# A two-layer decoder trunk on one core: value tiles, gate products, output tiles and one root in a new order

## The chip, the cores and the metric

The kernel runs on one core of one Trainium2 chip. The metric is device time in microseconds (us); the kernel before took 1231.44 us (median of 3 runs, 1231.26 to 1232.09).

## The reference, cut to what matters

320 tokens (256 of one prompt, 8 samples of 8) pass two layers of width 1024. All numbers are 32-bit floats.

- Layer 0: one input projection feeds differential attention (4 heads, two softmax maps each; samples also read a paged cache) and a convolution branch (gated unit, causal depthwise convolution of width 31, layer norm, swish). Attention is normalised by the root of its mean square, both halves are joined and go through an output projection.
- Layer 1: retention with 4 heads. Per head: q and k (256 wide, rotated), v (512 wide), gate g (512 wide); scores with a decay, a state carried from the first prompt chunk to the second, one stored state per sample; group norm, multiplied by swish(g), output projection.
- After each mixer `x = LN(alpha*x + mixer(x))`, then a mixture of 16 experts with a router shared by the layers: softmax, the best group of four, the best two in it; then `x = LN(alpha*x + moe(x))`.

## The kernel before, in words

Tokens are three tiles of 128, 128 and 64 rows (tile 2 holds the samples). TensorE (PE) works through a list written out by hand; VectorE (DVE), ScalarE (ACT), GpSimd (POOL) and the DMA queue on SyncE (SP) each have their own list, and semaphores join them. Every engine runs its list strictly in order, so an instruction that waits holds up all that stand behind it. The eight PSUM banks are handed out by a plan: `plan(name, bank)` gives each product a bank and a turn, `claim` makes PE wait until the product that had the bank before was read, `await_full` and `await_read` wait for a product and for its reading. Weight blocks of 2 MB go through six ring slots; a block is loaded when the last product from its slot is done (`last_job`), and `w_arrived` makes PE wait for it.

The stages in order of time:

1. Layer 0's mixer, to about 205 us. At its end PE runs the last sample attention (`values_sample(3)`, L1970 to L1985), turns the normalised attention (L2011) and the convolution (L2018), and multiplies by the output weights: product `("out0", n, t)` is column half n of tile t. PE takes both tiles of half 0, then both tiles of half 1 (L2030), then turns the samples' attention (L2036), then two split products for tile 2 (`split_sum`, L1859). ACT in this stretch runs, in order: `exp_sample(3)` (L1022), three Silu of the convolution (L1054), `turned_ws(3)`, the DMAs of the norm's scale and shift (`load_norm`), eight Square sums over attention (L1061), the root `rs_att` (L1064), then copies of turned tiles.
2. Norm and router of layer 0. `residual` (L1149) adds the products to x on DVE; after column half 1 of a tile, `tile_norm` (L1137) normalises it. In between it waits for `root`, the square root that ACT takes of the tile's variance. `turn_x` (L1801) makes PE transpose each tile once it is normalised, ACT copies the result to xT, and `logits(t)` (L1670) multiplies tile t by the router weights. Here `turn_x` is called so that PE runs the transposes of tile 0, tile 1, logits 0, tile 2, logits 1, logits 2.
3. Experts of layer 0, about 260 to 505 us: chunks of 64 rows, three sets of ring slots for the expert weights.
4. Norm after the experts, tile by tile on DVE, then `turn_x(("xT1",), 3)`: three sets of transposes. On ACT the root of tile t+1 stands ahead of the copies of tile t.
5. Layer 1's mixer, four heads of some 74 us each. A head on PE: four q and k products (L1821), the samples' v (L1859), v of tile 0 (L2076), (from head 1 on) the turned output of the head before, scores (L2109), turned keys `kd` (L2116, L2121), gate product 0, first state products `S1` (L2132), `o` of tile 0, then `sample_pair(0)`, v of tile 1, `sample_pair(1)`, gate 1, `sample_pair(2)`, `o` of tile 1 (L2150, L2154), second state products `S2` (L2159), gate 2, `sample_pair(3)`, gate 3. A `sample_pair` is eight products into the samples' output (L2086) and eight new-state products (L2097) in banks 2, 3, 4 and 6; `S2` has banks 2 and 3 in between. DVE adds the new states to the stored ones (L1624), takes the norm statistics of `o` (L1639 to L1645) and then reads `S2` (L1648), in this order. POOL masks the samples' keys (`kdm`, L828) for the sample pairs.
6. Layer 1's output projection: half 0 of tiles 0 and 1 (L2175), half 0 of tile 2 (L1859), then the same for half 1; norm, router, experts, final norm as in layer 0.

Of the kernel before, what the change touches and what calls it, by code (L numbers as in the profile page):

```python
# [23 lines left out]
P = 128  # L24
# [47 lines left out]
OUT0_ORDER = [(0, 0), (0, 1), (1, 0), (1, 1), (0, 2), (1, 2)]  # L72
# [107 lines left out]
def build(nc, a, o):  # L180

    with ExitStack() as ctx:
# [131 lines left out]
        def plan_mixer_c():  # L314
            for h in range(H):
# [3 lines left out]
                plan(("v", h, 2), 0)  # L319
                plan(("v", h, 0), 1)  # L320
# [3 lines left out]
                for name, b in ((("sc", h), 5), (("kd", h, 0), 0), (("kd", h, 1), 2), (("gg", h, 0), 6),  # L324
                                (("S1", h, 0), 3), (("S1", h, 1), 4), (("o", h, 0), 1), (("o", h, 2), 5), (("v", h, 1), 0),
                                (("gg", h, 1), 7), (("o", h, 1), 0), (("gg", h, 2), 7), (("gg", h, 3), 7)):
                    plan(name, b)
# [74 lines left out]
        for h in range(H):  # L402
            last_job[1, 3 * h] = ("qk", h, 1, 1)
            last_job[1, 3 * h + 1] = ("v", h, 1)
            last_job[1, 3 * h + 2] = ("gg", h, 3)
# [458 lines left out]
        def experts_act(act, l):  # L864
            Q = L[l]
            root(act, 2 * l, 0)
# [75 lines left out]
        def _(act):  # L942
# [137 lines left out]
            act.activation(rs_ao, ss_ao, ACT.Sqrt, bias=epsc[:, 0:1], scale=1.0 / DV_A).then_inc(S["att_std"], 1)  # L1080
            for i in range(2):
# [20 lines left out]
            for h in range(H):  # L1102
# [4 lines left out]

                await_full(act, ("v", h, 2))
# [4 lines left out]
                values(0)  # L1113
# [7 lines left out]
                values(1)  # L1121
# [27 lines left out]
        def residual(dve, link, name, k, lngb, order):  # L1149

            for some in order:
                for n, t in some:
                    z = SZ[t]
                    j = name + (n, t)
                    await_full(dve, j)
                    xs = x[0:z, t, n * 512:n * 512 + 512]
                    if t < 2:
                        dve.scalar_tensor_tensor(xs, xs, ALPHA, bank(j), ALU.mult, ALU.add).then_inc(read(j), 1)
                    else:
                        link(dve.scalar_tensor_tensor(xs, xs, ALPHA, bank(j)[HALF[0], :], ALU.mult, ALU.add))  # L1160
                        dve.tensor_tensor(xs, xs, bank(j)[HALF[1], :], ALU.add).then_inc(read(j), 1)
                    await_read(dve, j)
                    link(dve.bn_stats(stat[0:z, t, n, :], xs))
                    if n == 1:
                        tile_norm(dve, link, k, lngb, t)
# [215 lines left out]
        def _(dve):  # L1381
# [184 lines left out]
            residual(dve, link, ("out0",), 0, A["lngb"], [OUT0_ORDER])  # L1566
# [95 lines left out]
            residual(dve, link, ("out1",), 2, C["lngb"], [[(n, t) for t in range(3)] for n in range(2)])  # L1662
# [3 lines left out]
        def experts_pe(pe, l, turn_x):  # L1666
# [15 lines left out]
            turn_x(("xTm", l), 6 * l, after=lambda t: logits(t - 1) if t else None)  # L1682
# [117 lines left out]
        def _(pe):  # L1800
            def turn_x(name, done=None, after=None):  # L1801


                for t in range(3):
                    if done is not None:
# [218 lines left out]
            for n in range(2):  # L2024
                w_arrived(pe, 0, 5 + n)
                for t in range(2):
# [17 lines left out]


            turn_x(("xT1",), 3)
            for t in range(3):
                for i in range(2):
                    await_read(pe, ("xT1", t, i))

# [12 lines left out]
            for h in range(H):  # L2063
# [8 lines left out]
                def values(t):  # L2072
                    j = ("v", h, t)
                    claim(pe, j)
                    for k in range(KD):
                        ins = pe.matmul(bank(j), xT[:, k, cols_a(t)], w_block(1, 3 * h + 1)[:, k, :], start=k == 0, stop=k == KD - 1)  # L2076
                    ins.then_inc(full(j), 1)

# [19 lines left out]

                split_sum(("v", h, 2), xT, lambda k: w_block(1, 3 * h + 1)[:, k, :], KD)
                values(0)  # L2100
                if h:
                    turn_out(h - 1)

                pe.wait_ge(S["qk_rot"], 4 * h + 4)
# [20 lines left out]
                feature_major(("gg", h, 0), w, 0)  # L2125
# [17 lines left out]
                values(1)  # L2143
                sample_pair(1)
                feature_major(("gg", h, 1), w, P)
# [14 lines left out]
                feature_major(("gg", h, 2), w, 2 * P)  # L2160
# [5 lines left out]
            for n in range(2):  # L2166
                for r in range(2):
                    w_arrived(pe, 1, 12 + 2 * n + r)
                for t in range(2):
# [6 lines left out]
                    ins.then_inc(full(j), 1)  # L2176
                split_sum(("out1", n, 2), gT, lambda k: w_block(1, 12 + 2 * n + k // KD)[:, k % KD, :], 2 * KD)
# [30 lines left out]
```

## Time and profile before

| what | value |
|---|---|
| median of 3 runs | 1231.44 us |
| the profiled execution's own time | 1231.35 us |
| its span, first to last instruction | 1229.3 us |
| PE busy | 1041.1 us, 85% of the span |
| DVE, ACT, POOL busy | 425.8, 183.6, 146.7 us |
| mean granted TensorE clock | 0.915 of full speed |
| chain that ended last | PE 66%, DMA 19%, DVE 8% |

The profile is of one execution, and times in it count from the span's start. A row of the timeline gives start, length, engine, line, operation and tile; in square brackets stands how long the engine had been idle before it and what ended that. The clock is a share of 2.4 GHz.

### The profile page before, as it was taken

Reading aid. Unit: us, or ns where it says so; the run is one execution under the profiler, and the core shown is the slowest. Engines: PE = TensorE matmul, PEld = TensorE weight load, DVE = VectorE, ACT = ScalarE, POOL = GpSimd, SP = SyncE. Lnnn points to the kernel's source line nnn. Section 1 sums busy time; section 2 is a strip of 40 time slices with the busy share of each in tenths; the row PEclk is TensorE's granted clock in tenths of the full one; section 3 lists DMA queues with packets and bytes.
Section 4 is the critical chain, followed back from the end, with each engine's and each line's share of the span. In section 5 each row is a group of like instructions: output and inputs, shape, how many; then the busy total and the mean of one; then the engine's idle time right before and its main releaser. Section 6 shows DMA issues by size and latency. Waiting matters only on the chain.

```text
span 1229.3 us, 13787 instructions
## 1 busy us (share of the span) xinstructions
PE 1041.1 (85%) x4580; PEld 487.4 (40%) x4581; DVE 425.8 (35%) x959; ACT 183.6 (15%) x374; POOL 146.7 (12%) x254
## 2 busy tenths in 40 slices
PE   5999879459998999479999999998991899899880
PEld 4644544423332333154554655544451333333320
DVE  1998644621111111343524434351235111111116
ACT  1013340111111111111211112110010111111110
POOL 1012100120110010011303122020002101100100
PEclk9999889569998999779999999998985999999995
DMA  9713372928999999872837628269331689999934
GB/s 333 278 53 118 104 283 108 380 76 325 418 422 421 421 423 391 284 257 102 301 127 257 239 91 337 69 237 386 156 150 69 248 325 422 421 422 423 422 145 132
DMA packets 81935, 325.03 MB, mean 264 GB/s; under 512 B 8679, under 2 KB 17575, under 8 KB 73557
## 3 DMA queue, kind: packets, MB, share of 16 engines
q1 hardware_dynamic: 59469, 259.69, 53.7%
q0 software_dynamic: 16800, 47.96, 10.8%
q10 hardware_dynamic: 5616, 16.71, 4.1%
q8 instruction: 32, 0.52, 0.2%
q14 instruction: 18, 0.15, 0.0%
HBM read 301.04 MB, written 35.23 MB: 274 GB/s over the span
## 4 chain that ended last, share of the span: by engine, by line
PE 66%; DMA 19%; DVE 8%; issue 2%; SPq 2%; ACT 2%; POOL 1%; ACTq 0%; POOLq 0%; DVEq 0%
PE ps L1821 15%; PE ps L1736 14%; DMA scratch<-in_w_e_up_dram 9%; PE ps L1760 6%; DMA ring<-in_w_e_down_dram 6%; PE ps L2175 5%; PE ps L2076 5%; PE ps L1867 4%; PE ps L1859 2%; PE ps L2030 2%; SPq L554 2%; PE ps L2097 1%; DMA ring<-in_w_in_a_dram 1%; PE ps L2086 1%; PE ps L1679 1%
## 5 line engine op out<-in xcount | busy, mean ns | idle before, releaser
L1736 PE MATMUL ps<-ring,scratch 128*64 128x512 f32 x768 | 179.2, 621 | 17.2 <-DMA ring<-in_w_e_up_dram 11.2
L1821 PE MATMUL ps<-xT,ring 128*128 128x320 f32 x640 | 180.2, 441 | 1.5 <-ACT xT L861 0.8
L1821 PEld LDWEIGHTS ps<-xT,ring 128*128 128x128 f32 x640 | 122.5, 193 | 59.9 <-issue 12.0
L1344 DVE SCALAR_TENSOR_TENSOR scratch<-scratch,ps 64x512 f32<-64x512 f32 x38 | 28.4, 747 | 323.7 <-ACT scratch L887 323.7
L1736 PE MATMUL ps<-scratch 128*64 128x512 f32 x448 | 103.0, 614 | 10.8 <-DMA scratch<-in_w_e_up_dram 9.5
L1736 PEld LDWEIGHTS ps<-ring,scratch 128*64 128x64 f32 x768 | 55.8, 143 | 122.5 <-issue 109.9
L1760 PE MATMUL ps<-ring,scratch 128*64 128x512 f32 x384 | 87.1, 595 | 6.9 <-DMA ring<-in_w_e_down_dram 5.2
L1439 DVE SCALAR_TENSOR_TENSOR scratch<-scratch 128x256 f32<-128x256 f32 x240 | 74.8, 389 | 0.4 <-DVE scratch L1420 0.2
L887 ACT ACTIVATE scratch<-ps 64x512 f32<-64x512 f32 x38 | 22.4, 590 | 284.7 <-PE ps L1736 284.7
L1736 PEld LDWEIGHTS ps<-scratch 128*64 128x64 f32 x448 | 32.2, 141 | 70.8 <-issue 60.2
L2175 PE MATMUL ps<-ring,scratch 128*128 128x512 f32 x128 | 58.2, 617 | 0.8 <-issue 0.8
L1350 DVE COPY scratch<-ps 64x512 f32<-64x512 f32 x38 | 26.1, 688 | 93.7 <-PE ps L1760 93.7
L1722 PE MATMUL ps<-gen_sb,scratch 128*128 128x128 f32 x160 | 24.8, 301 | 39.7 <-DMA scratch<-x_rows,scratch 39.7
L2076 PE MATMUL ps<-ring,xT 128*128 128x512 f32 x128 | 57.1, 599 | 0.0
L1812 PE MATMUL ps<-gen_sb,x 128*128 128x128 f32 (+1 forms) x96 | 16.6, 341 | 40.7 <-DVE x L1147 27.3
L1760 PE MATMUL ps<-scratch 128*64 128x512 f32 x224 | 50.8, 595 | 0.0
L1760 PEld LDWEIGHTS ps<-ring,scratch 128*64 128x64 f32 x384 | 26.7, 137 | 56.3 <-issue 49.8
L1867 PE MATMUL ps<-ring,xT 128*128 128x512 f32 (+1 forms) x112 | 48.7, 593 | 0.0
L728 POOL DMA_INDIRECT y_rows<-scratch x20 | 20.3, 1013 | 223.6 <-DVE scratch L1350 223.6
L1722 PEld LDWEIGHTS ps<-gen_sb,scratch 128*128 128x128 f32 x160 | 20.6, 196 | 54.5 <-issue 54.5
L896 ACT ACTIVATE scratch<-ps 64x512 f32<-64x512 f32 x38 | 22.5, 591 | 119.5 <-PE ps L1760 119.5
L2175 PEld LDWEIGHTS ps<-ring,scratch 128*128 128x128 f32 x128 | 25.2, 199 | 33.1 <-issue 33.1
(342 smaller groups left out, 1044.6 us busy)
## 6 DMA issues: line engine op xcount, KB each, us to landing
ring<-in_w_e_gate_dram SPq DMA_DIRECT2D x22, 2048.0 KB, 19.8
ring<-in_w_e_up_dram SPq DMA_DIRECT2D x22, 2048.0 KB, 25.0
ring<-in_w_e_down_dram SPq DMA_DIRECT2D x22, 2048.0 KB, 29.4
scratch<-in_w_e_gate_dram SPq DMA_DIRECT2D x10, 2048.0 KB, 23.2
scratch<-in_w_e_up_dram SPq DMA_DIRECT2D x10, 2048.0 KB, 28.0
scratch<-in_w_e_down_dram SPq DMA_DIRECT2D x10, 2048.0 KB, 34.2
ring<-in_w_in_c_dram SPq DMA_DIRECT2D x8, 2048.0 KB, 11.9
ring<-in_w_in_a_dram SPq DMA_DIRECT2D x5, 2048.0 KB, 21.6
```

The costliest lines, as they stand in the source:

```text
L554: sp.dma_start(e_slot(3 * some + j), src).then_inc(gu_landed[l][some], 16)
L1344: dve.scalar_tensor_tensor(hid[HALF[hf], :], sg[HALF[hf], :], tabf[HALF[hf], bass.ds(i, 1), 2], ps[HALF[hf], B_GU + hf, :], ALU.mult, ALU. ...
L1350: dve.tensor_copy(yb[HALF[hf], 512:1024], ps[HALF[1 - hf], B_Y + hf, :]).then_inc(Q[f"yd_done{hf}"], 1)
L1439: ins = dve.scalar_tensor_tensor(out, ext, cwT[:, c, j:j + 1], out, ALU.mult, ALU.add)
L1722: ins = pe.transpose(ps[:, B_TR + k // 4, k % 4 * P:k % 4 * P + P], rows_of[:, k, :], ident)
L1736: ins = pe.matmul(ps[HALF[hf if j else 1 - hf], B_GU + hf, :], xgT[:, k, HALF[hf]], e_slot(3 * n + j)[:, k * D_FF:(k + 1) * D_FF], start=k ...
L1760: ins = pe.matmul(ps[HALF[1 - hf if n else hf], B_Y + hf, :], hidT[:, hf, j, :], e_slot(3 * s + 2)[:, j * D + n * 512:j * D + n * 512 + 51 ...
L1821: ins = pe.matmul(bank(j)[:, 0:TOK], w[:, k, k0:k0 + P], xT[:, k, :], start=k == 0, stop=k == KD - 1)
L1859: ins = pe.matmul(bank(j)[HALF[k % 2], :], lhsT[:, k, cols_a(2)], weights(k), start=k < 2, stop=k >= chunks - 2)
L1867: ins = pe.matmul(bank(j)[0:SZ[t], :], xT[:, k, cols_a(t)], w_block(0, 2 + n)[:, k, :], start=k == 0, stop=k == KD - 1)
L2076: ins = pe.matmul(bank(j), xT[:, k, cols_a(t)], w_block(1, 3 * h + 1)[:, k, :], start=k == 0, stop=k == KD - 1)
L2175: ins = pe.matmul(bank(j)[0:SZ[t], :], gT[:, r * KD + k, cols_a(t)], w[:, k, :], start=r + k == 0, stop=r + k == KD)
```

## The change

- ACT, end of layer 0's mixer: the eight Square sums stand ahead of `exp_sample(3)`, the root `rs_att` right behind it, then `turned_ws(3)`, the three Silu and `load_norm`.
- Output projections of both layers go by tile: both halves of tile 0, both of tile 1, then tile 2's split products. `residual` follows the same order. In layer 1 PE waits for all four weight blocks ahead of the first product.
- `root(act, 0, 0)` stands ahead of the copies of the samples' turned attention.
- Router of both layers: `turn_x` takes logits(t-1) ahead of the transposes of tile t (`ahead`), no longer behind them.
- `turn_x(("xT1",), 3)` takes head 0's v of tile t right behind the transposes of tile t; the roots of this norm stand right ahead of the copies of their own tile. The bank plan and ACT's copies of v in head 0 follow.
- Head 0: gate product 0 stands ahead of the scores, gate 1 where v of tile 1 stood, gate 2 where gate 1 stood, and nothing between `S2` and `sample_pair(3)`. Heads 1 to 3 keep their order.

```diff
-OUT0_ORDER = [(0, 0), (0, 1), (1, 0), (1, 1), (0, 2), (1, 2)]
+OUT_ORDER = [(n, t) for t in range(3) for n in range(2)]
...
+            for t in range(3):
+                plan(("v", 0, t), (1, 2, 0)[t])
...
-            root(act, 2 * l, 0)
+            if l:
+                root(act, 2 * l, 0)
...
-            exp_sample(3)
-            for t in range(3):
-                act.wait_ge(S["cn_pre"], t + 1)
-                act.activation(qkv[0:SZ[t], t, 0:512], qkv[0:SZ[t], t, 0:512], ACT.Silu).then_inc(S["cn_post"], 1)
-            turned_ws(3)
-            load_norm(act, 0, A["lngb"])
-
             for i in range(2):
                 await_read(act, ("O", i))
...
+            exp_sample(3)
             act.activation(rs_att, ss_att, ACT.Sqrt, bias=epsc[:, 0:1], scale=1.0 / DV_A).then_inc(S["att_std"], 1)
+            turned_ws(3)
+            for t in range(3):
+                act.wait_ge(S["cn_pre"], t + 1)
+                act.activation(qkv[0:SZ[t], t, 0:512], qkv[0:SZ[t], t, 0:512], ACT.Silu).then_inc(S["cn_post"], 1)
+            load_norm(act, 0, A["lngb"])
...
+            root(act, 0, 0)
             for i in range(2):
                 await_full(act, ("aoT", i))
...
-            root(act, 1, 0)
             for t in range(3):
-                if t < 2:
-                    root(act, 1, t + 1)
+                root(act, 1, t)
                 turned_x(act, ("xT1",), t)
...
-            turn_x(("xTm", l), 6 * l, after=lambda t: logits(t - 1) if t else None)
+            turn_x(("xTm", l), 6 * l, ahead=logits)
...
                 for t in range(3):
+                    if ahead and t:
+                        ahead(t - 1)
...
-                for t in range(2):
+            for t in range(2):
+                for n in range(2):
                     j = ("out0", n, t)
...
+            def first_values(t):
+                w_arrived(pe, 1, 1)
                 for i in range(2):
                     await_read(pe, ("xT1", t, i))
+                if t < 2:
+                    values_of(0, t)
+                else:
+                    sample_values(0)
+
+            turn_x(("xT1",), 3, after=first_values)
...
+                if h == 0:
+                    w_arrived(pe, 1, 2)
+                    feature_major(("gg", 0, 0), w_block(1, 2), 0)
                 pe.wait_ge(S["qk_rot"], 4 * h + 4)
...
-                values(1)
+                if h:
+                    values_of(h, 1)
+                else:
+                    feature_major(("gg", h, 1), w, P)
                 sample_pair(1)
-                feature_major(("gg", h, 1), w, P)
+                feature_major(("gg", h, 1 if h else 2), w, P if h else 2 * P)
                 sample_pair(2)
...
-                feature_major(("gg", h, 2), w, 2 * P)
+                if h:
+                    feature_major(("gg", h, 2), w, 2 * P)
                 sample_pair(3)
...
-            for n in range(2):
-                for r in range(2):
-                    w_arrived(pe, 1, 12 + 2 * n + r)
-                for t in range(2):
+            for n in range(4):
+                w_arrived(pe, 1, 12 + n)
+            for t in range(2):
+                for n in range(2):
                     j = ("out1", n, t)
...
+            for n in range(2):
                 split_sum(("out1", n, 2), gT, lambda k: w_block(1, 12 + 2 * n + k // KD)[:, k % KD, :], 2 * KD)
```

## Rows read from the trace of the kernel before

**Rows 1.** The page, second part: transfer rate in 40 equal slices of the span.

```profile
GB/s 333 278 53 118 104 283 108 380 76 325 418 422 421 421 423 391 284 257 102 301 127 257 239 91 337 69 237 386 156 150 69 248 325 422 421 422 423 422 145 132
```

**Rows 2.** Waits of PE: line, who ended them, us in total, times, longest.

```profile
PE ps L1812 <- DVE x L1147: 27.3, 4, 16.5
```

**Rows 3.** Timeline, ACT and PE, end of layer 0's mixer.

```profile
161.50 0.51 ACT L1022 ACTIVATE scratch<-ps,scratch 128x320 f32<-128x320 f32 x1
...
165.27 0.31 ACT L1061 ACTIVATE scratch<-scratch 128x128 f32<-128x128 f32 x1
...
165.41 0.62 PE L1985 MATMUL ps<-ring,scratch 128*8 128x128 f32 x16 [1.06 <-ACT scratch L1033]
...
168.72 1.28 ACT L1064 ACT_TABLE_LOAD   x1
...
172.07 1.12 PE L2011 MATMUL ps<-gen_sb,scratch 128*128 128x128 f32 x4 [4.25 <-DVE scratch L1557]
...
177.22 27.70 PE L2030 MATMUL ps<-ring 128*128 128x512 f32 x64 [0.41 <-ACT ring L1072]
```

**Rows 4.** The page, sixth part: the norm's shift, KB each, us to landing.

```profile
scratch<-in_ln_b_dram ACTq DMA_DIRECT2D x4, 512.0 KB, 12.9
```

**Rows 5.** Timeline, PE, router of layer 0: transposes of tile 0, logits 1 and 2.

```profile
213.41 1.16 PE L1812 MATMUL ps<-gen_sb,x 128*128 128x128 f32 x8
...
220.97 5.41 PE L1679 MATMUL ps<-wr,xT 128*128 128x16 f32 x32
```

**Rows 6.** Timeline, PE and ACT, router of layer 1: transposes, copies of tile 0.

```profile
908.80 2.29 PE L1812 MATMUL ps<-gen_sb,x 128*128 128x128 f32 x16
...
910.05 0.59 ACT L861 ACTIVATE xT<-ps 128x512 f32<-128x512 f32 x1
...
914.15 1.14 PE L1812 MATMUL ps<-gen_sb,x 64*128 64x64 f32 x8 [1.37 <-DVE x L1147]
```

**Rows 7.** Groups of PE by shape, 900 to 922 us: count, busy us, mean ns.

```profile
L1679 PE MATMUL ps<-wr,xT 128*128 128x16 f32 x32 | 5.4, 316 | 0.0
...
L1679 PE MATMUL ps<-wr,xT 128*64 128x16 f32 x16 | 1.9, 269 | 0.0
```

**Rows 8.** Stretches: us, busy of PE, PEld, DVE, ACT, POOL, granted clock, DMA share, GB/s.

```profile
534.70:538.00 3.30, 3.26 (x6) 2.19 (x7) 0.00 (x0) 0.00 (x0) 0.00 (x0) 0.50 1.03 384
...
913.00:914.20 1.20, 0.05 (x1) 0.06 (x1) 1.09 (x1) 0.00 (x0) 0.00 (x0) 0.89 1.07 430
```

**Rows 9.** Loads of layer 1's first blocks, issue times and us to landing.

```profile
L548 SPq DMA_DIRECT2D ring<-in_w_in_c_dram x2: 3412/5588/7763, 477.2 to 485.0; - x2
...
DMA to landing us min/median/max: 15.5/16.1/16.8
```

**Rows 10.** Timeline, PE, DVE and POOL, norm behind the experts and head 0.

```profile
519.48 1.94 PE L1812 MATMUL ps<-gen_sb,x 128*128 128x128 f32 x8 [16.48 <-DVE x L1147]
...
534.74 19.30 PE L1821 MATMUL ps<-xT,ring 128*128 128x320 f32 x64 [0.78 <-ACT xT L861]
...
557.56 7.13 PE L2076 MATMUL ps<-ring,xT 128*128 128x512 f32 x16
...
566.85 4.58 PE L1821 MATMUL ps<-xT,ring 128*128 128x320 f32 x16
...
567.88 2.35 POOL L828 TENSOR_SCALAR scratch<-scratch 128x128 f32<-128x128 f32 x4 [40.83 <-ACT scratch L1119]
...
592.78 3.19 DVE L1624 SCALAR_TENSOR_TENSOR ring<-ring,ps 128x512 f32<-128x512 f32 x4 [3.38 <-PE ps L2097]
...
597.09 4.47 PE L1821 MATMUL ps<-xT,ring 128*128 128x320 f32 x16
...
600.05 1.51 DVE L1648 SCALAR_TENSOR_TENSOR scratch<-scratch,ps 128x512 f32<-128x512 f32 x2
...
602.48 1.14 PE L2097 MATMUL ps<-scratch 32*128 32x512 f32 x8
```

**Rows 11.** Timeline, SP: the last output block of layer 1 is asked for.

```profile
805.10 0.37 SPq L548 DMA_DIRECT2D ring<-in_w_out_c_dram  x1
```

More of the change, by code:

```diff
@@ L326, in plan_mixer_c @@
                                 (("gg", h, 1), 7), (("o", h, 1), 0), (("gg", h, 2), 7), (("gg", h, 3), 7)):
-                    plan(name, b)
+                    if name != ("v", 0, 1):
+                        plan(name, b)
                 for m in range(4):
@@ L1105, in values @@
                     act.activation(vh[0:SZ[t], t, :], bank(("v", h, t))[0:SZ[t], :], ACT.Copy).then_inc(read(("v", h, t)), 1)
+                if h == 0:
+                    values(0)
+                    values(1)
                 await_full(act, ("v", h, 2))
@@ L1120, in _ @@
                 swish_gate(h, 0)
-                values(1)
+                if h:
+                    values(1)
                 swish_gate(h, 1)
@@ L1149, in residual @@
         def residual(dve, link, name, k, lngb, order):
[L1151 to L1165, printed above, removed]
+            for n, t in order:
+                z = SZ[t]
+                j = name + (n, t)
+                await_full(dve, j)
+                xs = x[0:z, t, n * 512:n * 512 + 512]
+                if t < 2:
+                    dve.scalar_tensor_tensor(xs, xs, ALPHA, bank(j), ALU.mult, ALU.add).then_inc(read(j), 1)
+                else:
+                    link(dve.scalar_tensor_tensor(xs, xs, ALPHA, bank(j)[HALF[0], :], ALU.mult, ALU.add))
+                    dve.tensor_tensor(xs, xs, bank(j)[HALF[1], :], ALU.add).then_inc(read(j), 1)
+                await_read(dve, j)
+                link(dve.bn_stats(stat[0:z, t, n, :], xs))
+                if n == 1:
+                    tile_norm(dve, link, k, lngb, t)
         def experts_dve(dve, link, l):
@@ L1661, in _ @@
             gate_out(H - 1)
-            residual(dve, link, ("out1",), 2, C["lngb"], [[(n, t) for t in range(3)] for n in range(2)])
+            residual(dve, link, ("out1",), 2, C["lngb"], OUT_ORDER)
             experts_dve(dve, link, 1)
@@ L1800, in _, with turn_x @@
         def _(pe):
-            def turn_x(name, done=None, after=None):
+            def turn_x(name, done=None, after=None, ahead=None):
                 for t in range(3):
+                    if ahead and t:
+                        ahead(t - 1)
                     if done is not None:
@@ L2043, in _, with values_of, sample_values @@
             experts_pe(pe, 0, turn_x)
-            turn_x(("xT1",), 3)
-            for t in range(3):
+            def values_of(h, t):
+                j = ("v", h, t)
+                claim(pe, j)
+                for k in range(KD):
+                    ins = pe.matmul(bank(j), xT[:, k, cols_a(t)], w_block(1, 3 * h + 1)[:, k, :], start=k == 0, stop=k == KD - 1)
+                ins.then_inc(full(j), 1)
+            def sample_values(h):
+                split_sum(("v", h, 2), xT, lambda k: w_block(1, 3 * h + 1)[:, k, :], KD)
+            def first_values(t):
+                w_arrived(pe, 1, 1)
                 for i in range(2):
                     await_read(pe, ("xT1", t, i))
+                if t < 2:
+                    values_of(0, t)
+                else:
+                    sample_values(0)
+            turn_x(("xT1",), 3, after=first_values)
             def turn_out(h):
@@ L2070, in _ @@
                 w = w_block(1, 3 * h + 1)
[L2072 to L2077, printed above, removed]
                 def sample_pair(m):
@@ L2124, in _ @@
                 w = w_block(1, 3 * h + 2)
-                feature_major(("gg", h, 0), w, 0)
+                if h:
+                    feature_major(("gg", h, 0), w, 0)
                 for t in (0, 2):
```

19 lines of the change are left out of this document (11 added, 8 removed).

## The prediction

> **What bounds the kernel now.** I read the page first: PE has work in 85% of the span. Then the transfer rates in 40 slices: from about 276 to 490 us they stand at 420 GB/s, so most of layer 0's expert stage is bound by transfers. The slice before them, 246 to 276 us, has 76 GB/s [rows 1]: the nine expert blocks that can be fetched ahead are in, the queue rests, and the flow begins again when PE frees the first set. An earlier router therefore moves the whole expert stage, bound by transfers or not. Third, the waits of PE: transposes that waited for a norm cost 27.3 us in four places [rows 2], 16.5 of them in one [rows 10]. The change works at these seams, so I read the timeline at each: end of layer 0's mixer with router, norm behind the experts with head 0, router of layer 1. Heads 1 to 3 keep their order, and the expert loops aren't touched: those terms are zero.
>
> **End of layer 0's mixer.** PE rests 4.25 us until 172.07, for an attention norm on DVE that itself waits for ACT's root [rows 3]. Before, ACT ran exp_sample(3) at 161.50, Silu, then eight Squares from 165.27 to the table load at 168.72, 0.43 us each; the root was ready 1.28 + 0.30 us later, at 170.3. After, the Squares stand at 161.5 and cost 3.45, so exp_sample(3) comes at 165.0 instead of 161.5, ends at 165.6, and with the table load and the root `rs_att` is ready at 167.2, 3.1 earlier. DVE needs 1.75 from root to PE's start (170.3 to 172.07), so the attention could be turned at 169.0. But what queues behind the late exp_sample(3) is late next: sample weights on DVE (0.8), their products on PE (0.9), ACT's copy (0.4) and the handovers, 2.6 us in all, an estimate; so the last sample attention begins at 168.2 instead of 165.41, takes the same 2.4 (165.41 to 167.82, the start of the 4.25 idle), and PE turns attention at 170.6. Gain 1.5. From there the 5.15 us to the output projection at 177.22 stay, Silu being ready by 171.1, before the convolution is turned: I take **-1.6**. Bounds: -3.0 if the root sets the end, and +1.0 if Square needs a table of its own behind Exp (two loads, 2.56, on that path). The trace has Square only behind Silu, without a load, so I take none.
>
> The change also makes three table loads of two here (root, Silu, root again). The third comes behind the last convolution copy and delays only the samples' attention, needed after 27.7 us of products. The table load of 168.72 was followed by the root with nothing in between. The Trainium skill, ScalarE: Activation LUTs, section "Table sets: the hidden batching unit", says to batch activations by set, not by function, and gives a switch 2.66 us with its drain; this order breaks the rule. By that figure the term would be near zero and the sum 1227.5, an estimate; the rows hold no drain.
>
> load_norm's two DMAs on ACT's queue move from 164.4 to about 171.5; with 12.9 us to landing [rows 4] they are in by 184.4, ahead of tile 0's norm, now at some 190 instead of 200. The four products stay 27.7 us in either order.
>
> **Routers.** Before: T0, T1, L0, T2, L1, L2 (T transposes, L logits); the copies to xT lie behind the next step. After: T0, L0, T1, L1, T2, L2, and each L stands behind its own copies. Those end at 910.64, 1.84 us after T0's start at 908.80 [rows 6], so T to L is 1.95, and 1.6 for the half-wide tile 2, an estimate. L0 and L1 together take 5.4 and L2 1.9 [rows 7]; L1 with L2 takes 5.41 [rows 5], so L1 is 3.5 at 1.2 GHz and L0, at 2.4, 1.9. After: 1.95 + 1.9 + 1.95 + 3.5 + 1.6 + 1.9 = 12.8 us from T0 to the last logit. Tile 2's norm, 5.2 us after the split products, is hidden (T2 comes 9.3 after T0). Before, layer 0 needed 220.97 + 5.41 - 213.41 = 13.0: **-0.2**. Layer 1 needed 914.15 + 1.07 + 5.4 - 908.80 = 11.8, as tile 2 was waited for only 1.37 us [rows 6]: **+1.0**. The price of L is set by the clock, which falls at about 913.9, 5 us after the products [rows 8]; I keep that. Bounds per router: -1.6 if L1 stays at 2.4 GHz, +2.4 if all behind T0 runs at 1.2.
>
> Early norms of tiles 0 and 1 save nothing themselves; they were done before PE's last split product. Four weight blocks awaited together cost nothing: the last is asked for at 805.10 [rows 11], needed past 836.
>
> **Norm behind the experts, and head 0.** The v products go into the waits for the norm. Their block, asked for at 485.0, lands at about 500.5 [rows 9]. All rows now from [rows 10]. T0 runs 519.48 to 521.4; ACT's copies are no longer held by the next root, so v of tile 0 begins 0.8 later, at 522.2. It takes 7.1 and starts at 1.2 GHz; the q and k products that start so now cost 19.3 against 4 x 4.4 = 17.6, with the clock at half to 538.0 [rows 8], so I add 1.8: 531.1. T1 is long ready; +1.95: 533.0; v of tile 1 to 540.1; T2 and copies 1.6: 541.7 (the root of tile 2, now behind T1's copies, makes that norm some 3 us late, unseen behind v of tile 1). Samples' v, 557.56 - 554.04 = 3.5: 545.2; q and k 17.6: 562.8; gate 0 4.4: 567.2, which hides the rotation on DVE; scores and keys, 564.6 to 566.85, 2.2: 569.4. Before, PE stood here at 571.3 without v of tile 1: gain 1.9 + 7.1 = 9.0.
>
> Two covers are gone. First, gate 0 stood between the turned keys and POOL's masked ones, which end at 570.23, 3.4 after the keys (566.85); PE now has only six 0.43 us products in between: 0.8 lost. Second, gate 2 stood between S2 and sample_pair(3), whose new states need S2's banks. DVE starts the new states of pair 2 at 592.78 and reads S2 by 601.56: 8.9 us. PE's own work from there is 4.4 to 597.09 and 1.0 of pair 3's first products (601.5 to 602.48): 5.4. Lost 3.5. Moving gate 1 and 2 forward keeps 4.4 us between the pairs, more than the 3.2 that DVE needs. Net **-4.7**; bounds -8.2 without the S2 wait, and +7.3 if 32 v instructions stay at 0.86 instead of 0.43 us.
>
> **Sum.** -1.6 - 0.2 - 4.7 + 1.0 = -5.5 on the profiled execution's 1231.35 us, of which 1229.3 are span (0.09 under the median): 1225.9 us.
>
> **Rivals.**
> *The clock stays up.* PE is busy more of each seam; if L1 in both routers runs at 2.4 GHz (-1.6 each) and v of tile 0 loses nothing (-1.8): 1220.9. For it: the seams have fewer holes. Against: the clock fell in both routers though PE was busy then with transposes and logits.
> *The gains are given back at the new waits.* First seam 0 (the late exp_sample(3) holds all), both routers 1.2 worse for copies that PE now sees, the rest as summed: -1.5, 1229.9. For it: six copies stand in the open. Against: L1 leaves the end.
> *The clock stays down.* v is now cut in three by waits of 0.8 us. If these hold PE at 1.2 GHz from T0 to the samples' v, 48 instructions lose some 17.3 us in place of 1.8, and the run is slower, 1231.35 - 5.5 + 15.5 = 1241.4; it decides from 13 more slow instructions of 0.43 (5.6 us) on. Against: q and k, without a rest, had the full clock from 538, 3.4 us after their start [rows 8]. The Trainium skill, Perfetto Trace Analysis, section "Matmul Optimizations", asks for matmuls back to back in batches because the engine's power follows its use; the half clock after the norm agrees with it, and what 0.8 us rests do no row shows.
>
> **How the numbers follow.** Forecast 0.68, its own range 1222.5 to 1228.8; clock stays up 0.12; given back 0.15; clock down 0.05. The range for 8 in 10 reaches from 1220.5, near the first rival, to 1230. A measurement here tells 0.2%, 2.5 us, from no change: faster is the forecast and the first rival, 0.80; same 0.15; slower 0.05.
>
> **What would show it.** The output projection starts at 175 to 176 us; T0 to last logit takes 12 to 14 us in both routers, with half clock in L1; v of tile 0 starts near 522 and takes 9; before pair 3's new states PE waits for DVE's reading of S2 for 3 to 4 us; head 0's last gate product ends near 603. I am wrong if the S2 wait is missing, if logits run at full clock throughout, or if the v products stay slow for more than 5 us.

## The result and the profile after

The changed kernel takes 1229.93 us (median of 20 runs, 1226.31 to 1234.08) against 1232.53 for the kernel before in the same measurement (20 runs, 1230.47 to 1236.64): ratio 0.9975, 95% interval 0.9966 to 0.9985, or -3.1 us (-4.2 to -1.9). Measured twice more (below), the ratio was 0.9958 (0.9943 to 0.9973) and 0.9976 (0.9960 to 0.9991). The forecast was -5.5. Of the 44 runs of the changed kernel in these measurements 21 lie at 1225.3 to 1228.5 and 23 at 1229.6 to 1234.1, with nothing in between; profiles of both kinds are compared under e13 to e15, and without them the median can't be understood.

The profiled execution after took 1232.52 us (span 1230.7) and belongs to the long kind. PE is busy for 1048.4 us in place of 1041.1, 85% of the span in both. Where the time went is read by stage. The table takes lengths between the same events in the profiles, so that a later start drops out (T0 stands for the first transposes of a norm); "long" are four profiles of the changed kernel (the one after, e1, e12, e13), "short" two (e14, e15).

| stretch | before | long | short | forecast |
|---|---|---|---|---|
| layer 0: `turned_ws(2)` on ACT to the output projection | 16.00 | 14.1 | 14.1 | -1.6 |
| router 0: T0 to the last logit | 12.97 | 13.67 to 13.85 | 12.16 | -0.2 |
| experts 0: first gate-up block to T0 of layer 1 | 258.19 | 259.0 to 259.5 | 256.9, 257.2 | 0 |
| head 0: T0 to head 1's first v product | 105.80 | 104.2 to 104.4 | 104.1, 103.9 | -4.7 |
| head 3's first v product to T0 of router 1 | 136.22 | 134.7 | 134.7 | 0 |
| router 1: T0 to the last logit | 11.83 | 12.7 | 12.7 | +1.0 |
| experts 1: first gate-up block to the last product | 240.20 | 242.6 to 242.8 | 242.6, 242.5 | 0 |

The end of layer 0's mixer, timeline of the changed kernel, ACT and PE, against [rows 3]:

```profile
163.07 0.28 ACT L1037 ACTIVATE scratch<-ps 128x128 f32<-128x128 f32 x1 [4.14 <-PE ps L1980]
...
166.81 0.53 ACT L1027 ACTIVATE scratch<-ps,scratch 128x320 f32<-128x320 f32 x1
...
167.45 1.28 ACT L1063 ACT_TABLE_LOAD   x1
168.74 0.30 ACT L1063 ACTIVATE scratch<-scratch,epsc 128x8 f32<-128x8 f32 x1
...
169.68 1.04 PE L1994 MATMUL ps<-ring,scratch 128*8 128x128 f32 x16 [0.47 <-ACT scratch L1038]
...
172.71 1.97 PE L2020 MATMUL ps<-gen_sb,scratch 128*128 128x128 f32 x8
...
177.19 3.24 PE L2040 MATMUL ps<-ring 128*128 128x512 f32 x7 [0.51 <-ACT ring L1076]
```

The execution is 1.85 us late here already (`turned_ws(2)` stood at 161.22). The idle 4.25 us ahead of the turned attention are gone: the row at 172.71 has no bracket, since the last sample attention, now held by the late exp_sample(3), ends right ahead of it. In their place PE rests 2.95 us before that attention, until 168.29.

Head 0, timeline of PE and POOL in the changed kernel, from the norm to head 1, against [rows 10]:

```profile
521.56 1.94 PE L1821 MATMUL ps<-gen_sb,x 128*128 128x128 f32 x8 [16.40 <-DVE x L1155]
524.47 8.62 PE L2060 MATMUL ps<-ring,xT 128*128 128x512 f32 x16 [0.97 <-ACT xT L865]
...
572.08 1.96 PE L2155 MATMUL ps<-scratch 128*128 128x512 f32 x4 [0.76 <-ACT scratch L1123]
572.28 2.36 POOL L832 TENSOR_SCALAR scratch<-scratch 128x128 f32<-128x128 f32 x4 [42.68 <-ACT scratch L1126]
...
593.71 1.88 PE L2185 MATMUL ps<-scratch 128*128 128x512 f32 x4
...
600.00 2.09 PE L2116 MATMUL ps<-scratch 32*128 32x512 f32 x8 [3.41 <-DVE scratch L1655]
602.02 23.77 PE L1830 MATMUL ps<-xT,ring 128*128 128x320 f32 x80
```

Of the forecast's two waits the second stands where it was put: 3.41 us ahead of pair 3's new states, released by DVE's reading of S2. The first has the forecast's length (0.76 us, 0.8 forecast) but another cause: PE waits at S1 for ACT's copy of the turned keys, while POOL's masked keys, which were to hold it, are ready at 574.64, before PE asks for them at 574.83. New is what stands behind the second: the eight new-state products take 2.09 us where pairs 0 to 2 take 1.14 each, and the next 80 products 23.77 in place of 21.80 (that many, at full clock, in the same kernel from 547.30). The stretches of the changed kernel say why (columns: stretch, its length, PE busy with the count, granted clock, DMA share, GB/s):

```profile
598.00:600.00 2.00, 0.00 (x0) 0.80 0.95 313
600.00:602.00 2.00, 2.00 (x8) 0.50 0.94 367
602.00:604.00 2.00, 2.00 (x8) 0.50 0.45 172
604.00:606.00 2.00, 2.00 (x5) 0.50 0.03 8
606.00:608.00 2.00, 2.00 (x9) 0.99 0.93 342
```

In the rest the granted clock fell from 2.4 to 1.2 GHz and stayed there for 6 us after PE had work again. In the kernel before, the same stretches stand at 1.00 throughout. My theory from here: the rest cost its length, as forecast, and some 3 us more behind it. The rival: the missing 3 us were lost in the routers and the expert stages.

### The profile page after: what moved, and what is told of

Same layout as the page of the kernel before. It is cut to its first block, busy times and chain, and to the rows that moved or that the text cites. A ratio compares the mean times of both kernels' runs of the same rounds, so it can differ in the third digit from the quotient of the medians.

```text
span 1230.7 us, 13790 instructions
## 1 busy us (share of the span) xinstructions
PE 1048.4 (85%) x4580; PEld 489.1 (40%) x4581; DVE 426.1 (35%) x959; ACT 185.5 (15%) x375; POOL 147.1 (12%) x254
## 4 chain that ended last, share of the span: by engine, by line
PE 67%; DMA 19%; DVE 6%; issue 3%; SPq 2%; ACT 2%; POOL 1%; ACTq 0%; POOLq 0%; DVEq 0%
PE ps L1743 15%; PE ps L1830 15%; DMA scratch<-in_w_e_up_dram 9%; PE ps L1767 6%; DMA ring<-in_w_e_down_dram 6%; PE ps L2060 5%; PE ps L2202 5%; PE ps L1876 4%; PE ps L1868 3%; PE ps L2040 2%; SPq L558 2%; PE ps L2116 1%; DMA ring<-in_w_in_a_dram 1%; PE ps L2105 1%; PE ps L1686 1%
## 5 line engine op out<-in xcount | busy, mean ns | idle before, releaser
L1743 PE MATMUL ps<-ring,scratch 128*64 128x512 f32 x768 | 182.7, 631 | 19.9 <-DMA ring<-in_w_e_up_dram 13.8
L1830 PEld LDWEIGHTS ps<-xT,ring 128*128 128x128 f32 x640 | 123.2, 194 | 61.5 <-issue 13.7
L1767 PE MATMUL ps<-ring,scratch 128*64 128x512 f32 x384 | 87.1, 595 | 3.1 <-ACT scratch L896 1.7
L1767 PEld LDWEIGHTS ps<-ring,scratch 128*64 128x64 f32 x384 | 26.7, 137 | 52.6 <-issue 49.8
L1821 PE MATMUL ps<-gen_sb,x 128*128 128x128 f32 (+1 forms) x96 | 16.2, 331 | 28.9 <-DVE x L1155 16.4
```

Of the source, the lines that this page charges most:

```text
L1743: ins = pe.matmul(ps[HALF[hf if j else 1 - hf], B_GU + hf, :], xgT[:, k, HALF[hf]], e_slot(3 * n + j)[:, k * D_FF:(k + 1) * D_FF], start=k ...
L1767: ins = pe.matmul(ps[HALF[1 - hf if n else hf], B_Y + hf, :], hidT[:, hf, j, :], e_slot(3 * s + 2)[:, j * D + n * 512:j * D + n * 512 + 51 ...
L1830: ins = pe.matmul(bank(j)[:, 0:TOK], w[:, k, k0:k0 + P], xT[:, k, :], start=k == 0, stop=k == KD - 1)
```

## The experiments

Each run was timed against the kernel before in the same measurement; differences in microseconds are the ratio's, at 1232 to 1234 us. Lengths by stage are from the profile of the run. Seven runs have an edit at one place or do one part of the change, three put edits together, five are the changed kernel itself.

**e1_again**: no edit.

> The changed kernel once more, unaltered. Theory (the 3.4 us that PE rests before pair 3's new states of head 0, behind DVE's reading of S2, let TensorE's clock fall to 1.2 GHz, which costs about 3 us more): -3 us against the kernel before as a mean, with times in two groups some 3 us or more apart; in this profile, a granted clock of 0.5 from 600 to 605 us if the run is of the long group, 1.0 if it is of the short one. Rival (the missing 3 us are lost in the routers and the expert stage): the rest is 3.4 us here too, the clock stays at 1.0 behind it, and head 0 (T0 to head 1's first v product, 105.88 us before) is shorter by 4.7.

Measured: 1227.97 us, -5.2 (-7.0 to -3.3); six of its nine runs are short ones, the profiled one is long. The rest was 3.41 us again, the granted clock 0.50 from 600 to 606, head 0 104.38 us. The loss sits where the theory puts it; the sum of this measurement would have borne the forecast, though head 0 didn't.

**e2_busy_wait** fills the rest with work that nobody needs:

```diff
-                    pe.matmul(bank(j), kd[:, 1, c * P:c * P + P], vh[:, 1, :], start=True, stop=True).then_inc(full(j), 1)
+                    for again in range(5 if h == 0 and c else 1):
+                        ins = pe.matmul(bank(j), kd[:, 1, c * P:c * P + P], vh[:, 1, :], start=True, stop=True)
+                    ins.then_inc(full(j), 1)
```

> The changed kernel with the second S2 product of head 0 written four more times, 0.94 us each, 3.8 us of PE work in the 3.4 us rest; nothing is taken away. Theory: the clock has no rest to fall in, 1.0 from 596 to 606 us, the next q and k products take 21.8 us for 80 and not 23.7, new states 1.07 and not 2.09: head 0 3 us shorter than with the fall, -2.6 us (3.0 less 0.4 for the longer filler) against a changed kernel whose clock fell, 0 to +0.4 against one whose clock did not. Rival: no fall to prevent or another cause of it, +0.4 us against the changed kernel, and where the clock fell, it falls at the same place.

Measured: 1229.22 us, -3.9 (-5.7 to -2.3). Timeline of PE in this run, then two of its stretches (columns as above):

```profile
592.46 5.31 PE L2186 MATMUL ps<-scratch 128*128 128x512 f32 x12
...
598.74 1.14 PE L2116 MATMUL ps<-scratch 32*128 32x512 f32 x8
599.81 21.80 PE L1830 MATMUL ps<-xT,ring 128*128 128x320 f32 x80
```

```profile
598.00:600.00 2.00, 2.00 (x17) 1.00 1.03 418
600.00:602.00 2.00, 2.00 (x8) 1.00 0.72 274
```

PE does 3.4 us of useless work in place of 3.4 us of rest, and head 0 is 101.37 us long: 3.0 less than in e1, 4.4 less than before. The products behind are back at 1.14 and 21.80. This is the forecast's -4.7 but for 0.3: the term was missing the clock and little else. In the sum the 3 us don't show against e1 in the same measurement (+1.2 us); this comes back under e13 to e15.

**e11_half_wait** is the same edit with `range(3 ...)`, two extra products in place of four.

> The changed kernel with the second S2 product of head 0 written two more times, not four: 1.9 us of PE work in the 3.4 us rest, so that some 1.5 us of it stay. If a rest of this size still lets the clock fall: head 0 104.3 us as in the changed kernel, granted clock 0.5 behind the rest. If it doesn't: 101.4 as with the rest filled, and the clock 1.0 throughout; -2.9 us in that stage. I expect the second, since head 0 has rests of 0.8 to 1.0 us at full clock behind which no fall shows.

Measured: 1229.10 us, -4.1 (-5.4 to -2.6); head 0 101.35. Timeline of PE in this run, then two stretches:

```profile
600.01 1.14 PE L2116 MATMUL ps<-scratch 32*128 32x512 f32 x8 [1.70 <-DVE scratch L1655]
601.08 21.80 PE L1830 MATMUL ps<-xT,ring 128*128 128x320 f32 x80
```

```profile
598.00:600.00 2.00, 0.31 (x4) 1.00 0.98 315
600.00:602.00 2.00, 1.99 (x12) 1.00 0.89 350
```

A rest of 1.70 us is left and the clock stays at 2.4 GHz. Here the rest costs its length alone; the whole rest cost its length and 3 us.

**e3_s2_cover** puts real work there: gate 3 of head 0 moves ahead of pair 3. ACT reads gate 2 ahead of its wait for the variance (both gates have bank 7), and head 1's first two q and k products take banks 1 and 3.

```diff
-                if h:
-                    feature_major(("gg", h, 2), w, 2 * P)
+                feature_major(("gg", h, 2 if h else 3), w, 2 * P if h else 3 * P)
                 sample_pair(3)
-                feature_major(("gg", h, 3), w, 3 * P)
+                if h:
+                    feature_major(("gg", h, 3), w, 3 * P)
...
+                if h == 0:
+                    swish_gate(h, 2)
                 act.wait_ge(S["on_var"], 2 * h + 1)
```

> The changed kernel with gate 3 of head 0 between the S2 products and pair 3, where gate 2 stood in the kernel before; ACT reads gate 2 ahead of its wait for the norm's variance, and the first two q and k products of head 1 take banks 1 and 3, nothing else. 4.4 us of work lie in the 3.4 us rest. Theory: the rest goes (-3.4) and the fall of the clock with it (-3.0 where it fell): -4 to -6.4 us against the changed kernel, head 0 from T0 to head 1's first v product 98 to 100 us. Rival (the rest is paid at the next wait, since DVE then sets the end of head 0): -1 us or less, with PE waiting for DVE or ACT at head 1's first products or at the turned outputs of head 0.

Measured: 1226.44 us, -7.0 (-9.5 to -4.7). Timeline of PE:

```profile
593.11 4.47 PE L1833 MATMUL ps<-xT,ring 128*128 128x320 f32 x16
...
598.50 1.14 PE L2119 MATMUL ps<-scratch 32*128 32x512 f32 x8
599.57 17.49 PE L1833 MATMUL ps<-xT,ring 128*128 128x320 f32 x64
```

No bracket is left, and PE doesn't wait for DVE at the next place either. Head 0 takes 99.12 us, 5.3 less than in e1, inside the expected 98 to 100. The whole would be 6.4 (3.4 of rest, 3.0 of clock), but v of tile 0 took 10.06 us here (8.62 to 8.82 in the other profiles so far). Against e1, whose median is that of a short run, the sum gained 1.5 only, below what was expected.

**e4_router_back** and **e5_router_mix** change the router alone. The first calls `turn_x` as the kernel before; the second takes both logits between the transposes of tile 1 and of tile 2:

```diff
-                    if ahead and t:
-                        ahead(t - 1)
+                    if ahead and t == 2:
+                        ahead(0)
+                        ahead(1)
```

> The changed kernel with the router's transposes and logits in the order of the kernel before (T0, T1, L0, T2, L1, L2), all else as changed. By the two profiles the new order cost +0.7 us in layer 0 and +0.9 in layer 1 from T0 to the last logit (13.68 against 12.97, 12.73 against 11.87). Theory: -1.6 us against the changed kernel, of it -0.7 and -0.9 in the two routers. Rival (the routers' length is set by when the clock falls, not by the order): within 0.5 us of the changed kernel in both.

> The changed kernel with the router's steps in the order T0, T1, L0, L1, T2, L2: L0 covers the copies of tile 1, and L1 lies ahead of the wait for tile 2's norm. By the rows of the last profiles: two T 1.2 each with up to 0.6 of wait, L0 and L1 1.9 each at full clock or 3.6 at half, T2 1.1, its copies 0.6, L2 1.9. Theory (the order sets the routers' length, and the fall of the clock some 5 us after the last large products the price of what comes late): T0 to the last logit 10.2 to 11.5 us in both routers, against 13.7 and 12.7 in the changed kernel and 11.9 and 12.3 with the old order: -4.7 to -3.4 us in all against the changed kernel. Rival (an earlier end of PE's work only brings the fall of the clock forward, and the experts' first products pay for it): -2 us or less in all, with the first gate-up block of the experts at 10 us or more in place of 8.4 to 9.

Measured: e4 1226.94 us, -5.7 (-7.8 to -3.6), 1.0 under e1; routers 11.85 and 12.26 us. e5 1223.62 us, -9.7 (-11.6 to -8.0); routers 9.96 and 10.32. Router 0, timeline of PE, in the changed kernel and then in e5:

```profile
213.38 1.16 PE L1821 MATMUL ps<-gen_sb,x 128*128 128x128 f32 x8
215.32 2.12 PE L1686 MATMUL ps<-wr,xT 128*128 128x16 f32 x16 [0.78 <-ACT xT L865]
217.27 1.95 PE L1821 MATMUL ps<-gen_sb,x 128*128 128x128 f32 x8
220.00 3.57 PE L1686 MATMUL ps<-wr,xT 128*128 128x16 f32 x16 [0.78 <-ACT xT L865]
...
225.20 1.86 PE L1686 MATMUL ps<-wr,xT 128*64 128x16 f32 x16 [0.57 <-ACT xT L865]
```

```profile
211.73 1.16 PE L1822 MATMUL ps<-gen_sb,x 128*128 128x128 f32 x8
213.47 1.13 PE L1822 MATMUL ps<-gen_sb,x 128*128 128x128 f32 x8 [0.58 <-DVE x L1168]
214.44 3.76 PE L1686 MATMUL ps<-wr,xT 128*128 128x16 f32 x32
218.12 1.14 PE L1822 MATMUL ps<-gen_sb,x 64*128 64x64 f32 x8
219.83 1.86 PE L1686 MATMUL ps<-wr,xT 128*64 128x16 f32 x16 [0.56 <-ACT xT L865]
```

The changed order shows three waits for ACT's copies, 0.57 to 0.78 us each, and the second transposes and the second logits run at half clock (1.95 and 3.57 us). In e5 one such wait is left, and both logits together take 3.76 us, since they are all but done when the clock falls (at 217.8; in the changed kernel's profile at 216.9). The order sets the length, by copies in the open and by what lies ahead of the fall. The moment of the fall has its share: against a short run of the changed kernel (12.16 us, e14), where it comes as late as here, e5's order still gains 2.2 us in router 0, but e4's only 0.3; in router 1 e4 gained 0.45 of the 0.9 expected. The first gate-up block of experts 0 took 9.83 us in e5, near the 10 that the rival had named, but the sum gained what the theory said.

**e7_mixer_only** and **e8_head0_only** do one part of the change alone in the kernel before: e7 ACT's new order at the end of layer 0's mixer, e8 the values and gates of head 0.

```diff
+            for i in range(2):
+                await_read(act, ("O", i))
+                ...
             exp_sample(3)
-            for t in range(3):
-                ...
+            act.activation(rs_att, ss_att, ACT.Sqrt, bias=epsc[:, 0:1], scale=1.0 / DV_A).then_inc(S["att_std"], 1)
             turned_ws(3)
```

> The kernel before with one part of the change: ScalarE's order at the end of layer 0's mixer (Squares ahead of exp_sample(3), the root ahead of Silu, load_norm behind). By the profiles: the output projection starts 1.1 to 1.9 us earlier than at 177.2. Theory: all later stages keep their lengths, -1.6 us. Rival (the expert stage of layer 0 is bound by transfers and takes the gain back): 0, with the stage from the first gate-up to layer 1's first transposes as much longer.

> The kernel before with one part of the change: head 0's values behind the norm and its gates between the pairs; router, output projection and the end of layer 0's mixer as before. Theory (the rest before pair 3 lets the clock fall): head 0 from T0 to head 1's first v product 104.2 to 104.4 us against 105.8, a granted clock of 0.5 behind the rest, -1.5 us. Rival (head 0 by itself gains the forecast 4.7, and another part of the change spoils it): 101 us, -4.7.

Measured: e7 1229.99 us, -3.6 (-5.1 to -2.2), the stretch to the output projection 14.14 us against 16.00, router 12.85, experts 0 256.93. The gain isn't taken back there; the sum gained more than the stage's 1.9. e8 1228.66 us, -3.6 (-5.4 to -1.6), head 0 104.17 us with the rest of 3.41 and the same products at 2.09 us behind it. Head 0 alone loses its 3 us just as in the whole change, so no other part spoils it.

**e6_cover_back** (e3 with e4) and **e9_cover_mix** (e3 with e5).

> The two runs before put together: gate 3 of head 0 between S2 and pair 3, and the router in the order of the kernel before. Theory (the two causes lie in different stages and add): head 0 from T0 to head 1's first v product 98 to 99.5 us, routers 11.9 and 12.3, the sum -4 to -7 us against the changed kernel as measured the second time (1228.0), so 1221 to 1224. Rival (a gain in one stage moves the later stages against the moments at which the clock changes, and about as much is lost there): within 2 us of either alone, 1225 to 1227, with longer expert stages (over 258 and 241 us).

> The changed kernel with both remedies: gate 3 of head 0 between S2 and pair 3, and the routers as T0, T1, L0, L1, T2, L2. Theory (they lie in different stages and add): routers 10.0 and 10.3 us as with the order alone, head 0 98.4 to 99.1 as with the gate alone; against the run with the gate and the old router order (1222.0) -1.9 -1.9 = -3.8: 1218. Rival (the clock's moments move and the expert stages pay it back): 1220 to 1222, the expert stages 1 to 2 us longer than 257.3 and 240.6.

Measured: e6 1222.02 us, -11.3 (-13.2 to -9.4), head 0 97.70, routers 11.89 and 12.26. e9 1219.15 us, -13.6 (-16.4 to -10.9), head 0 99.16 (v of tile 0 slow again), routers 9.85 and 10.38. Both add up about as expected, and the rivals don't hold in the sum, though experts 1 of e6 is 242.69 as that rival had it, and that of e9 241.93, 1.3 above the 240.6 given there.

**e10_early_out** tests the theory at another place. In the profiles so far PE rests 3.10 us ahead of head 3's turned outputs. The edit to e9 moves the half of out1 (0, 0) that needs heads 0 and 1 alone into this rest:

```diff
+            for h in range(H - 1):
+                for e in range(4):
+                    await_read(pe, ("oT", h, e))
+            w_arrived(pe, 1, 12)
+            claim(pe, ("out1", 0, 0))
+            for k in range(KD):
+                pe.matmul(bank(("out1", 0, 0)), gT[:, k, cols_a(0)], w_block(1, 12)[:, k, :], start=k == 0, stop=False)
             turn_out(H - 1)
...
-                    for r in range(2):
+                    for r in range(0 if n + t else 1, 2):
```

> The last kernel and one thing more: the first eight products of layer 1's output projection, tile 0 (heads 0 and 1, 3.5 us), stand ahead of head 3's turned outputs, where PE rests 3.10 us for DVE in every profile so far. Nothing is added, only moved. Theory (a rest of 3 us costs its length and then the half clock behind it, wherever it stands): the rest goes, -3.1 + 0.4 for the longer cover, and the stretch behind it, now at a granted clock of 0.56 to 0.58 for 8 us, stays at 1.0, another -2 to -3: -4.5 to -5.5 us from head 3's first v product to router 1, against 134.5 to 134.9 us before it: 1213. Rival (the fall there has another cause than the rest): -2.7, 1215, with the half clock still there.

Measured: 1211.49 us, -20.2 (-22.7 to -17.6), the fastest of all. Timeline of PE and two of its stretches, first in e9, then in e10:

```profile
821.37 3.70 PE L2090 MATMUL ps<-gen_sb,scratch 128*128 128x128 f32 x12 [3.10 <-DVE scratch L1670]
```

```profile
822.00:826.00 4.00, 3.16 (x12) 0.50 1.04 438
826.00:830.00 4.00, 4.00 (x5) 0.50 0.88 252
```

```profile
818.14 7.03 PE L2200 MATMUL ps<-ring,scratch 128*128 128x512 f32 x16
825.01 2.30 PE L2090 MATMUL ps<-gen_sb,scratch 128*128 128x128 f32 x12
```

```profile
821.00:825.00 4.00, 4.00 (x10) 1.00 0.98 409
825.00:829.00 4.00, 3.16 (x15) 1.00 0.50 168
```

From head 3's first v product to router 1 e10 takes 128.46 us, e9 135.85: -7.4, more than the 4.5 to 5.5 expected; against the unedited changed kernel (134.7) it is -6.2, as behind the same rest the clock fell earlier in e9 than there. Of the 7.4, 3.1 is the rest, 1.4 the turned outputs (3.70 to 2.30), and by subtraction 2.9 the output products that ran at half clock in e9. The cover is longer than I had reckoned (7.03 us, not 3.5), but its products are only moved, so that costs nothing. A second rest, in another stage, released by other work: again its length and about as much or more behind it. Router 1 gives 0.8 back (11.20 us against 10.38), as the clock falls earlier there: both logits take 5.15 us against 4.34.

**e12_again, e13_look, e14_look, e15_look**: no edit.

> The changed kernel unaltered a third time: its first measurement gave -3.1 us against the kernel before, its second -5.2. If nothing but chance lies between these, the third falls between -2.5 and -6, and the profile has head 0 at 104.2 to 104.4 us and the routers at 13.6 and 12.7 as both profiles before.

> The changed kernel unaltered, for its profile alone. Its times fall in two groups, 1225 to 1228 and 1230 to 1234, and all three profiles so far are of the long one. If this one is short (below 1229): theory A, the rest before pair 3 keeps the clock at 1.0 there (head 0 at 101.4 us in place of 104.2 to 104.4); theory B, the rest costs the same in both groups (104.3), and the short runs gain in the experts' stages (first gate-up block 8.4 to 9 us in place of 10, stages 257 and 240.5 in place of 259 and 242.6).

> As the look before: a further profile of the changed kernel. If it is short, theory A: head 0 at 101.4 us; theory B: head 0 at 104.3, and the experts' stages shorter by 2 each. If it is long: head 0 104.3, stages 259 and 242.6, routers 13.7 and 12.7.

> As the two looks before, with the same expectations: a short run shows either head 0 at 101.4 us (A) or shorter expert stages with head 0 at 104.3 (B).

Measured: e12 1230.37 us, -3.0 (-4.9 to -1.1), about as expected. e13 to e15: 1232.74, 1227.88 and 1227.68 us, so two of them are short runs. Their head 0 is as long as in the long ones (104.06 and 103.91), with 3.42 us of rest and 2.09 us of products behind it: theory A falls, the fall of the clock in head 0 happens in both kinds. The kinds part in layer 0 (router 12.16 against 13.7 us, experts 0 shorter by 2). Experts 1 is as long in both, so theory B is right for one stage of its two. Stretches of PE in the long run e12, whose T0 stands at 212.65, then in the short run e14, T0 at 212.49:

```profile
216.00:218.00 2.00, 2.00 (x11) 0.50 0.91 250
...
262.00:266.00 4.00, 4.00 (x12) 0.50 0.28 86
```

```profile
215.00:217.00 2.00, 2.00 (x20) 1.00 0.94 334
217.00:219.00 2.00, 1.18 (x10) 0.94 0.91 287
...
262.00:266.00 4.00, 4.00 (x18) 0.86 0.16 60
```

Same work, same order, the same start to 0.2 us: in the long run the clock is down by 216, in the short run it holds to nearly 219, and at the experts' first block it is back earlier. What decides between the kinds no run shows. In the nine profiles with the changed router order the fall came 3.3 to 3.6 us after T0 seven times and 6.3 twice; in the five with the order of e4 or of e5 (e4, e5, e6, e9, e10) it came 6.1 to 6.9 us after T0 each time. So the order may move the fall too, which is not shown: in e7 it came at 6.9 and in e8 at 4.3, both with the orders of the kernel before. Nor do the two stages always go together: e3 has a router 0 of the long kind (13.62) and a short experts 0 (256.81). The kinds also hide e2's and e11's gain in the sum: their 23 runs lie at 1226.95 to 1230.43, and both profiles have layer 0 of the long kind (router 13.6 and 13.7, experts 0 259.3 and 259.2). Against the 23 long runs of the changed kernel (mean 1231.5) they are 2.4 us shorter in the mean (1229.0), but none of them is as short as a short run less 3 us would be. Against all 44 runs (mean 1229.6) the gain is 0.6: the 3 us are shown in head 0, not in the kernel's time. Why the two edits show no short run stays open.

## Why the prediction went as it did, step by step

- **End of layer 0's mixer, -1.6: held, -1.9.** The late exp_sample(3) became what the end waits for, as said, and e7 alone shows the same 14.1 us. The parts fit less well: the turned attention gains 1.2 us (1.5 forecast), as the last sample attention takes 3.0 us and not 2.4, and from there to the output projection it is 4.5 us in place of 5.15, where no gain was forecast; that the sum fits so well is in part luck. The root's table load took 1.28 us, and the root began 0.01 us behind it. The Trainium skill, ScalarE: Activation LUTs, section "What ACT_TABLE_LOAD costs", gives a switch 2.66 us with its drain; these rows show no drain, and the stage's -1.9 decides against the term near zero that the prediction had estimated from that figure.
- **Router 0, -0.2: missed by 0.9 to 1.1 in long runs (+0.7 to +0.9) and by 0.6 the other way in short ones (-0.8).** The clock's fall was taken from the kernel before as a fixed moment; it moves by some 3 us between runs of one kernel.
- **Router 1, +1.0: held, +0.9.** L1 ran at half clock (3.57 us), the waits for copies are the estimated ones.
- **Head 0, -4.7: this is the step that failed, by 3 us.** Its other parts came out in size: v of tile 0 in 8.62 us, from T0 to the samples' v 22.15 (22.2 forecast), to the end of the turned keys 49.8 (49.9), then 0.76 of wait (0.8, by luck: it was put down to POOL and was ACT's), the S2 wait 3.41 (3.5). The S2 wait was priced at its length alone. The prediction had, for the rival "clock stays down", weighed rests of 0.8 us against the clock, and did not ask it of the rest of 3.5 us that it had itself put into the plan. e2 and e11 give the size: 2.9 to 3.0 us. The trace of the kernel before already held such a case. Timeline of PE there at head 3's turned outputs, then its stretches (columns as above):

```profile
832.17 3.71 PE L2060 MATMUL ps<-gen_sb,scratch 128*128 128x128 f32 x12 [3.10 <-DVE scratch L1660]
```

```profile
830.00:832.00 2.00, 0.00 (x0) 1.00 1.01 205
832.00:836.00 4.00, 3.71 (x12) 0.50 1.00 426
836.00:842.00 6.00, 5.27 (x7) 0.50 0.95 311
```

  A rest of 3.10 us for DVE, and 10 us at 1.2 GHz behind it: read beside the planned rest of 3.5 us, these rows would have shown that the length was not the whole price.
- **Zero terms.** Stages that the change doesn't touch were put at zero. Experts 1 is 2.3 to 2.6 longer in all six profiles of the changed kernel, experts 0 0.8 to 1.3 longer or 1.0 to 1.3 shorter, and head 3 to router 1 1.5 shorter. Of that last, 1.3 is head 3's turned outputs, 3.71 us above and 2.39 in the changed kernel, as the clock was down by 832 there and fell at 834.7 here, behind the same rest. That the change does this is not shown: e3 and e9 have 3.70 again. In the first gate-up block of experts 1 the row shows how: 955.19 us, 9.96 long, with the granted clock at 0.50 to 959 and 0.66 to 962, where the kernel before had 0.59 and 1.00 and 8.53 us. Only this one block is shown by rows; the rest of the 2.4, and that the router's order is what shifts the clock's rise, is argued. For it speaks that four of the five profiles with the old order have 240.2 to 240.6, against it e6 with 242.7.
- **The sum.** -5.5 was forecast; the profiles' stages give about -4 in short runs and 0 in long ones against a kernel before that was itself profiled in one of its shorter runs (1231.35, with 1232.4 to 1233.6 the medians of later measurements). 1229.93 lies outside the forecast's own range (to 1228.8), just inside the one for 8 in 10 (to 1230), and next to the time of the rival "gains given back" (1229.9). That is chance: this rival took the end of layer 0's mixer for lost, and it held. None of the prediction's signs of being wrong appeared; what failed stood outside them.
- **The other rivals.** "The clock stays up" fell with the half-clock logits. "The clock stays down" fell too: v of tile 0 took 8.62 us (8.9 forecast), and from 528 the granted clock was 1.00. A rest of 3.41 us brought a granted clock of 0.50, one of 1.70 left it at 1.00. The first agrees with the page Perfetto Trace Analysis of the Trainium skill, section "Matmul Optimizations", which wants products back to back because power follows use.

## What to carry to other kernels

Price a wait of the tensor engine by its length and by what it does to the products behind it: rests of 3.4 and 3.1 us cost 6.4 and 6.2 to 7.4 us here, one of 1.7 us only its own length. Look in the profile at hand for rests as long as the planned one, and read what stands behind them. A moved piece of work is also a cover that is missing at its old place; if the plan shows the wait that follows, look for work that can stand there (gate 3, half of an output product) in the same edit. And before a difference of 3 us is explained from one profile before and one after, take a second profile of the same kernel, since the untouched stages alone differed by 2 us between runs.

## What the hardware showed that I had not expected

The granted clock falls at another moment in runs of one program with the same start: about 216 us in e12 and close to 219 in e14, which goes with 1.5 to 1.7 us in router 0 and, in these runs, 2 us in the expert stage behind it. Useless products in a rest (e2) made the stretch 3 us shorter than leaving PE idle. And v of tile 0, behind 16 us of waiting for the norm, took 8.5 to 8.8 us in most profiles but 10.06 in e3 and 10.11 in e9, because the clock came back later (6.0 us after its start in e3, 3.1 in the changed kernel's first profile).
